# Two-layer hybrid trunk with grouped experts: router statistics from squared columns, per-token norm factors by GpSimd's power, down weights laid out by column halves

**Trace summary.** How to read it: one execution, slowest core, us unless ns; L and a number is a source line. 1 busy time by engine, 2 the same in 40 slices (tenths; PEclk the granted TensorE clock), 3 DMA queues, 4 the chain that set the end, 5 groups by cost and what they waited for, 6 DMA issues and landing times.

```text
span 1096.0 us, 14834 instructions
## 1 busy us (share of the span) xinstructions
PE 1022.6 (93%) x6006; PEld 692.0 (63%) x6006; DVE 501.4 (46%) x1141; ACT 303.3 (28%) x573; POOL 18.4 (2%) x14
## 2 busy tenths in 40 slices
PE   5999999999999999989989999999999999967676
PEld 3755668888787455535567556888888865533234
DVE  2134378786663333324231444985375344322224
ACT  3232213251403332313242212333331143211122
POOL 0000110000000000000000002000000000000000
PEclk9999999999999999979999999999999999988898
DMA  9982526585987879999996324655269579999993
GB/s 370 399 328 77 190 99 265 214 347 199 408 361 298 347 313 429 428 428 425 426 429 256 114 116 154 240 221 230 80 279 427 219 301 428 428 428 426 428 428 156
DMA packets 24252, 332.63 MB, mean 304 GB/s; under 512 B 2816, under 2 KB 3072, under 8 KB 4224
## 3 DMA queue, kind: packets, MB, share of 16 engines
q1 hardware_dynamic: 24192, 331.76, 73.6%
HBM read 330.70 MB, written 1.05 MB: 303 GB/s over the span
## 4 chain that ended last, share of the span: by engine, by line
PE 73%; DMA 18%; DVE 3%; SPq 2%; ACT 1%; POOL 1%; issue 1%; POOLq 0%; another core or an unknown queue 0%; DVEq 0%
PE pair L586 16%; PE pair L643 11%; DMA extra<-in_w_gu 8%; PE pair L735 8%; DMA extra<-in_w_down 7%; PE pair L914 7%; PE pair L880 5%; PE pair L932 4%; PE pair L942 4%; PE pair L609 3%; DMA ring<-in_w_in 3%; PE pair L817 3%; PE pair L850 3%; PE pair L652 2%; SPq L481 2%; PE pair L748 1%
## 5 line engine op out<-in xcount | busy, mean ns | idle before, releaser
L586 PE MATMUL pair<-hT,ring 128*128 128x256 f32 x832 | 182.0, 380 | 0.0
L586 PEld LDWEIGHTS pair<-hT,ring 128*128 128x128 f32 x832 | 157.6, 190 | 22.2 <-issue 1.0
L643 PE MATMUL pair<-ring,hT 128*128 128x512 f32 (+1 forms) x384 | 150.7, 549 | 0.0
L643 PEld LDWEIGHTS pair<-ring,hT 128*128 128x128 f32 x384 | 70.4, 190 | 69.9 <-issue 69.8
L914 PE MATMUL pair<-ring,qT 128*32 128x512 f32 x704 | 88.8, 645 | 15.4 <-DMA ring<-in_w_gu 15.4
L880 PEld LDWEIGHTS pair<-gate,hT 128*128 128x128 f32 x640 | 76.0, 195 | 19.8 <-issue 19.8
L1221 DVE SCALAR_TENSOR_TENSOR extra<-ring,cond,extra 128x512 f32<-128x512 f32 x112 | 84.2, 752 | 4.0
L880 PE MATMUL pair<-gate,hT 128*128 128x128 f32 x640 | 81.3, 282 | 0.7 <-DVE gate L1531 0.7
L914 PE MATMUL pair<-extra,qT 128*32 128x512 f32 x448 | 57.7, 646 | 19.2 <-DMA extra<-in_w_gu 19.2
L1593 DVE TENSOR_TENSOR gate<-pair,gate 128x256 f32<-128x256 f32 x18 | 7.6, 425 | 139.7 <-ACT gate L1152 139.7
L942 PEld LDWEIGHTS pair<-gate,bT 128*128 128x128 f32 x288 | 53.7, 191 | 22.6 <-issue 15.9
(11 more groups left out here) (289 smaller groups left out, 1253.2 us busy)
## 6 DMA issues: line engine op xcount, KB each, us to landing
ring<-in_w_gu SPq DMA_DIRECT2D x38, 2048.0 KB, 24.0
extra<-in_w_gu SPq DMA_DIRECT2D x26, 2048.0 KB, 28.3
ring<-in_w_ada SPq DMA_DIRECT2D x24, 2048.0 KB, 11.6
ring<-in_w_down SPq DMA_DIRECT2D x21, 2048.0 KB, 31.0
ring<-in_w_in SPq DMA_DIRECT2D x14, 2048.0 KB, 34.9
ring<-in_w_gates SPq DMA_DIRECT2D x12, 2048.0 KB, 7.5
extra<-in_w_down SPq DMA_DIRECT2D x11, 2048.0 KB, 20.4
ring<-in_w_branch SPq DMA_DIRECT2D x6, 2048.0 KB, 7.5
```

Of the source, the lines that this page charges most:

```text
L586: m = mm(dst[:, j * S:(j + 1) * S], w[:, k, j * P:(j + 1) * P], rhs[:, k, :], start=k == 0, stop=k == KD - 1)
L643: m = mm(dst[:, 512 * t:512 * t + n], hT[:, k, t * P:t * P + P], w[:, k, :], start=k == 0, stop=k == KD - 1)
```

**Timings so far.**

- device time, median of 3: 1096.65 us (1095.91 to 1099.49)
- the profiled execution: 1097.75 us, span 1096.0 us
- TensorE busy: 1022.6 us (93%)
- VectorE, ScalarE, GpSimd busy: 501.4, 303.3, 18.4 us
- chain that ended last: TensorE 73%, DMA 18%, VectorE 3%, ScalarE 1%, GpSimd 1%
- moved by DMA: 332.63 MB, 304 GB/s over the span
- granted TensorE clock, mean: 0.977

**Task.**

```python
def rms_norm(x, g):
    xf = x.astype(F32)
    y = xf * lax.rsqrt(jnp.mean(xf * xf, -1, keepdims=True) + NORM_EPS)
    return (y * g.astype(F32)).astype(x.dtype)
...
def moe_ffn(h, router_w, router_b, w_gate, w_up, w_down):
    bn, s_len, d = h.shape
    t = h.reshape(bn * s_len, d)
    affinity = jax.nn.sigmoid((t @ router_w).astype(F32))
    biased = (affinity + router_b.astype(F32)).reshape(-1, N_GROUPS, EXPERTS_PER_GROUP)
    group_score = jnp.sum(lax.top_k(biased, GROUP_SCORE_TOPK)[0], -1)
    best_group = jnp.argmax(group_score, -1)
    in_group = jnp.take_along_axis(biased, best_group[:, None, None], axis=1)[:, 0]
    _, local = lax.top_k(in_group, TOP_K)
    ...
    for e in range(N_EXPERTS):
        he = jax.nn.silu(t @ w_gate[e]) * (t @ w_up[e])
        y = y + combine[:, e:e + 1] * (he @ w_down[e])
    return y.reshape(bn, s_len, d)
...
    for l in range(DEPTH):
        ...
        h = rms_norm(x, norm_attn_g[l]) * (1.0 + scale1) + shift1
        x = x + gate1 * mixer_block(h, ...)
        h = rms_norm(x, norm_ffn_g[l]) * (1.0 + scale2) + shift2
        x = x + gate2 * moe_ffn(h, router_w, router_b, w_gate[l], w_up[l], w_down[l])
    return rms_norm(x, final_norm_g)
```

**Patch.**

1. Router stretch: the transposes of `xT` by tokens are no longer cut into `out1` but come after the logits. The squares are taken from `xT` itself by ScalarE, four of eight blocks are folded away by two additions on GpSimd, and TensorE sums the rest over partitions with a column of ones, so that each token's sum stands on its own partition. Its root's reciprocal is one `pow` with -0.5 on GpSimd, on 128x2 values, in place of ScalarE's square root and VectorE's reciprocal. `rowsT` is copied by VectorE. The contest of the four experts takes fewer VectorE operations.
2. The norm of the second layer and the final norm: sums by token as above, the same `pow` on 128x2 values, and TensorE spreads the result over the partitions by a product with the identity matrix.
3. The down weights lie by halves of the output columns, `dn0` the first 512 and `dn1` the last 512, each with the whole hidden width. The last group's loop stands by itself: its gathers come between its gate and up pieces, its `dn1` is fetched as two halves of 1 MB, and the scatter of the first column half stands ahead of the products of the last 1 MB.
4. ScalarE copies both halves of the down product, the second in two parts; VectorE copied the second half.

```diff
...
-        w_down=given["w_down"].reshape(DEPTH, NG, EG, FB, P, D).transpose(0, 1, 3, 4, 2, 5).reshape(DEPTH, NG, FB, P, SLOT))
+        w_down=given["w_down"].reshape(DEPTH, NG, EG, FB, P, 2, D // 2).transpose(0, 1, 5, 4, 3, 2, 6).reshape(DEPTH, NG, 2, P, SLOT))
...
                 wait_free(before)
+                if item[1:] == (NG - 1, "dn1"):
+
+                    for i in range(FB):
+                        half = slice(SLOT // FB * i, SLOT // FB * (i + 1))
+                        sp.dma_start(buffer(s)[:, half], source(item)[:, half]).then_inc(ev("last_landed" if i else f"landed{s}"), 16)
+                    return
...
+            def reciprocal_root(done):
+                nc.gpsimd.tensor_tensor(tokstat[:, 1, :], tokstat[:, 0, :], minus[:].broadcast_to([P, TT]), ALU.pow).then_inc(ev(done), 1)
+            gp.wait_ge(ev("minus_set"), 1)
             for l in range(DEPTH):
                 if l:
-                    filled(gp, l, "norm1")
+                    taken(gp, l, "norm1")
+                    reciprocal_root("norm_root")
...
+                gp.wait_ge(ev("early_squares"), 3 * l + 2)
+                nc.gpsimd.tensor_tensor(toksq[0][:, 0:2, :], toksq[0][:, 0:2, :], toksq[0][:, 2:4, :], ALU.add).then_inc(ev("four_summed"), 1)
+                gp.wait_ge(ev("four_summed"), l + 1)
+                gp.wait_ge(ev("early_squares"), 3 * l + 3)
+                nc.gpsimd.tensor_tensor(toksq[0][:, 0:2, :], toksq[0][:, 0:2, :], toksq[1][:, 0:2, :], ALU.add).then_inc(ev("six_summed"), 1)
+                taken(gp, l, "toksum")
+                reciprocal_root("tok_root")
+            gp.wait_ge(ev("var3"), 1)
+            reciprocal_root("norm_root")
...
+            def token_sums(dst, block, first=False, last=False):
+
+                for t in range(TT):
+                    m = mm(dst[:, t:t + 1], block[:, t * P:(t + 1) * P], ones[:, 0:1], start=first and t == 0, stop=last, skip_group_check=True)
+                return m
+
...
+            def spread(dst, n):
+
+                pe.wait_ge(ev("norm_root"), n)
+                for t in range(TT):
+                    m = mm(dst[:, t * P:(t + 1) * P], tokstat[:, 1, t:t + 1].broadcast_to([P, P]), ident, start=True, stop=True)
+                return m
...
-                for k in range(KD):
-                    if k % 2 == 0:
-                        pe.wait_ge(ev("squared1"), 4 * l + k // 2 + 1)
-                    m = mm(dst[:, 0:S], ones[:], squares[:, k, :], start=k == 0, stop=k == KD - 1)
-                m.then_inc(full_of(l, "norm1"), 1)
-                if l:
-                    keep_clock(psum[1][:, 0:256], 7)
+                    for k in range(KD):
+                        if k % 2 == 0:
+                            pe.wait_ge(ev("squared1"), k // 2 + 1)
+                        m = mm(dst[:, 0:S], ones[:], squares[:, k, :], start=k == 0, stop=k == KD - 1)
+                    m.then_inc(full_of(l, "norm1"), 1)
+                else:
+                    all_token_sums(dst, l).then_inc(full_of(l, "norm1"), 1)
+                    keep_clock(psum[1][:, 0:256], 5)
+                    spread(claim(l, "rstd"), l).then_inc(full_of(l, "rstd"), 1)
+                    keep_clock(psum[1][:, 0:256], 3)
                     pe.wait_ge(ev("scatter_added"), last * 4 + 3)
...
                 for j in range(4):
-                    if j == 2:
-                        pe.wait_ge(ev("rwg_ready"), l + 1)
-                        taken(pe, l, "out0")
-                        claim(l, "rrows")
-                        for t in range(TT):
-                            claim(l, f"xt{t}")
-                        router_rows(range(0, 4))
-                        by_token(range(0, 4))
                     for k in range(KD):
                         m = mm(dst[:, j * S:(j + 1) * S], w[:, k, j * P:(j + 1) * P], merged[:, k, :], start=k == 0, stop=k == KD - 1)
                     if j == 1:
                         m.then_inc(ev("half_out"), 1)
                 m.then_inc(full_of(l, "out1"), 1)
...
+                pe.wait_ge(ev("rwg_ready"), l + 1)
+                taken(pe, l, "out0")
+                router_rows(range(0, 4))
+                pe.wait_ge(ev("five_added"), l + 1)
+                router_rows((4, 5))
+                sums_of = claim(l, "toksum")
+                pe.wait_ge(ev("six_summed"), l + 1)
+                token_sums(sums_of, toksq[0][:, 0, :], first=True)
+                token_sums(sums_of, toksq[0][:, 1, :])
+                pe.wait_ge(ev("six_added"), l + 1)
+                router_rows((6,))
                 taken(pe, l, "out1")
-                router_rows(range(4, KD)).then_inc(full_of(l, "rrows"), 1)
-                by_token(range(4, KD))
+                router_rows((7,)).then_inc(full_of(l, "rrows"), 1)
+                pe.wait_ge(ev("late_squares"), 2 * l + 1)
+                token_sums(sums_of, toksq[1][:, 2, :])
+                pe.wait_ge(ev("late_squares"), 2 * l + 2)
+                token_sums(sums_of, toksq[1][:, 3, :], last=True).then_inc(full_of(l, "toksum"), 1)
                 dst = claim(l, "logits")
...
+                for t in range(TT):
+                    dst = claim(l, f"xt{t}")
+                    for k in range(KD):
+                        m = tr(dst[:, k * P:(k + 1) * P], xT[:, k, t * P:t * P + P], ident)
+                    m.then_inc(full_of(l, f"xt{t}"), 1)
                 idle = psum[2][:, 512:768]
-                keep_clock(idle, 4)
                 ada_columns(l, "colC", "adaC", 2, 64)
-                keep_clock(idle, 5)
+                keep_clock(idle, 3)
...
+                def down(g, half, fs=range(FB)):
+                    w = buffer(WHERE[(l, g, f"dn{half}")][0]).rearrange("p (f e n) -> p f e n", f=FB, e=EG)
+                    for f in fs:
+                        for e in range(EG):
+                            m = mm(psum[2][CAP * e:CAP * e + CAP, 512 * half:512 * half + 512], heT[:, f, CAP * e:CAP * e + CAP],
+                                   w[:, f, e, :], start=f == 0, stop=f == FB - 1)
+                    if FB - 1 in fs:
+                        m.then_inc(ev(READ[f"dn{half}"]), 1)
+
+                def scatter(half, v):
+                    for j in range(4):
+                        if half == 0 and j == 0:
+                            pe.wait_ge(ev("yslot0_ready"), v + 1)
+                        if half and j % 2 == 0:
+                            pe.wait_ge(ev("yslot1_ready"), 2 * v + (j // 2 + 1))
+                        m = mm(psum[3 - half][:, j * S:(j + 1) * S], yslot[:, (4 * half + j) * P:(4 * half + j + 1) * P],
+                               slotsT, start=True, stop=True)
+                        if j % 2:
...
+                with pe.Fori(start, last) as v:
+                    def gather_between(i):
+                        if i == 1:
+                            pe.wait_ge(ev("slots_ready"), v + l + 2)
+                        if i in (1, 2):
+                            gather(v + 1, i - 1)
+                    hidden(g, v, gather_between)
+                    turn_he(v)
+                    pe.wait_ge(ev("heT_ready"), v + 1)
+                    pe.wait_ge(ev("scatter_added"), v * 4 + 3)
+                    landed((l, g, "dn0"))
+                    down(g, 0)
+                    landed((l, g, "dn1"))
+                    down(g, 1, (0,))
+                    pe.wait_ge(ev("slotsT_ready"), v + 1)
+                    scatter(0, v)
+                    pe.wait_ge(ev("last_landed"), 16 * (l + 1))
+                    down(g, 1, (1,))
+                    scatter(1, v)
                 pe.wait_ge(ev("hg_act"), last + l + 1)
                 pe.wait_ge(ev("hg_dve"), last + l + 1)
                 pe.wait_ge(ev("scatter_added"), last * 4 + 1)
 
...
-                if k % 2 == 0:
-                    pe.wait_ge(ev("squared1"), 4 * DEPTH + k // 2 + 1)
-                m = mm(psum[0][:, 0:S], ones[:], squares[:, k, :], start=k == 0, stop=k == KD - 1)
-            m.then_inc(ev("final_sum"), 1)
+            all_token_sums(psum[0], DEPTH).then_inc(ev("final_sum"), 1)
+            spread(psum[1], DEPTH).then_inc(ev("final_spread"), 1)
...
-                def half_squares(half):
-                    for t in range(TT):
-                        if half:
-                            filled(ac, l, f"xt{t}")
-                        else:
-                            ac.wait_ge(ev("half_turned"), TT * l + t + 1)
-                        ins = act(unread[t][:, 512 * half:512 * half + 512], bank(l, f"xt{t}")[:, 512 * half:512 * half + 512], ACT.Square,
-                                  accum_out=tokstat[:, 3 * half, t:t + 1])
-                    return ins
-                half_squares(0)
-                act(spare_act[:], ones[:, 0:1], ACT.Sqrt)
-                filled(ac, l, "rrows")
-                act(rowsT, bank(l, "rrows")[:, 0:S], ACT.Copy).then_inc(taken_of(l, "rrows"), 1)
-                half_squares(1).then_inc(ev("tok_squared"), 1)
```

(98 more changed lines are left out.)

131 lines of the change are left out of this document (57 added, 74 removed).

**Forecast.** Among the experts the kernel waits for weights, a stream starting when the router stretch ends. 2 x 3.1 + 3.4 + 3.0 = 12.6 us, taken as 12, gave 1084.5 us, 8 times in 10 between 1079 and 1091.

**Effect.** The edit hardly moved the run time (-0.22%).

| | before | after |
|---|---|---|
| device time, median of 20 | 1097.33 us | 1095.18 us (1092.53 to 1099.74) |
| ratio after to before | | 0.9978, 95% interval 0.9968 to 0.9988 |
| the profiled execution, span | 1097.75 us, 1096.0 us | 1092.81 us, 1090.7 us |
| VectorE, GpSimd busy | 501.4, 18.4 us | 484.6, 26.3 us |
| TensorE busy | 1022.6 us | 1021.2 us |

The change made the kernel 2.4 us faster (1.3 to 3.5 us by the interval). I had forecast 12 us. The profiled execution after is one of the faster ones of its kernel (1092.81 us against a median of 1095.18 us), so the difference of the two traces as a whole is larger than the measured gain; stages have to be compared one by one.

The account below looks back on a forecast made before the run.

Parts of the forecast that it names:

- the end of the first layer's experts with the norm behind it: Between the layers: 3 us saved, with five clock-keeping matmuls standing ahead of the spread.
- the end of the kernel: Last expert stage and final norm: some 3.4 us saved together.
- That what the stretch saves reaches the end: Weight stream behind the router stretch, both layers: it starts when the stretch ends, so the saving arrives in full.
- Router stretch, 3.1 us a layer: Output projection to the experts' first gather: matmuls and transposes moved out, a shorter way to affinities, shorter contests; 3.1 us a layer.
- four router products and eight transposes: Middle of out1: these leave it, the transposes taking 1.09 us later on; about 1.5 us go.
- its four parts: Add to affinities, 5.5 us to about 4.3: adds 0.9, squares and sums 1.3, scaling and power 1.1, logits and sigmoid 0.8.
- squares and token sums: Router stretch behind the add: squares and four short sums take 1.3 us.
- The shorter contest of the experts: Router stretch on VectorE: shorter contests save 0.4 us.
- The squares' sum in the norms: End of each expert stage: 3.62 us, mostly behind the scatter, becomes about 1.1 us behind the last square.
- Root and reciprocal, 2.7 us to 1.5 us: Norms: reciprocal of 1.75 us, with root and scaling 2.7 us, becomes power and spread of about 1.5 us.
- Last group, 1.8 us a layer: Behind the last landing: half the second half down product and half the scatter move ahead, less a short wait; 1.8 us.
- The rival named in the prediction: All four places: power and handovers some 4 us each, thinner clock-keeping lowers TensorE's clock; about 1101 us; chance of slower 0.04.

**Why the prediction was wrong: 12 us forecast, 2.4 us measured.**

The forecast was 3.1 us for the router stretch of each layer (from the output projection to the first gather of the experts), 3 us for the end of the first layer's experts with the norm behind it, and 3.4 us for the end of the kernel. The measured gain is 2.4 us (1.3 to 3.5).

**Main cause.** Two things together. The larger one: the change frees less time on TensorE's in-order queue than was forecast. Stage by stage, with the stretches and the norm taken at the full clock, the traces show 6.8 us saved instead of 12.6 (4.4 us in the two stretches, 2.1 us in the last groups, nothing between the layers, 0.3 us at the end). The smaller one: part of what it frees is lost again where TensorE's clock falls to its lower level in or behind the new, thinner stretches; the traces have 2.2 us of that on average, which leaves 4.6 us, and in the kernels with new parts the executions with a low mean clock take longest. What lies between these 4.6 us and the measured 2.4 us is not shown stage by stage. Single parts put on the old kernel say the same: the new norms alone made it slower by 2.4 us (ratio 1.0022, interval 1.0008 to 1.0036), where a gain of 2.8 us had been expected of them (power and shorter sums, 1.6 us at the end and 1.2 us between the layers), and the new router stretch alone brought 1.2 us (0.9989, 0.9969 to 1.0009), where 6.2 us had been expected. Within the new kernel the loss by the norms is smaller or none: with the old norms put back it took 0.5 us less, give or take 2 us.

**That what the stretch saves reaches the end: right.** The transfers pause ahead of the second layer's experts before and after (DMA share 0.03 and 0.02) and run at a DMA share of 1.01 behind (427 and 428 GB/s). In the second layer the first gather came 4.1 us earlier after the change (882.59 against 886.71), and the visits among the landing waits came 4.1 us earlier too (the one at 1024.64 us at 1020.54). What was missing was not lost in the stream.

**Router stretch, 3.1 us a layer: the term was mis-sized.** At full clock the stretch went from 40.88 to 38.67 us, 2.2 us. 1.6 us of that come from the four router products and eight transposes that left the second half of the output projection, as forecast. Behind the add the forecast was 4.3 us to the affinities (its four parts, 0.9, 1.3, 1.1 and 0.8 us, add up to 4.1) and the trace shows 5.2 us, in the same parts 0.9, 2.6, 1.0 and 0.7. So one term was wrong: squares and token sums, put at 1.3 us, took 2.6 us, because TensorE spends 2.1 us on the two pairs of sums, one of them ahead of the last router products. The shorter contest of the experts gave 0.3 us of the 0.4 forecast. A token sum has one column to stream and still holds TensorE for 0.11 to 0.13 us a record. Beside each of these records the trace has the load of a block of 128 columns (32 loads in 3.76 us between the layers); that the load sets the pace is inferred from the two running side by side. The Trainium skill, TensorE: Matmul & The Clock Gate, section LDWEIGHTS (loading the stationary operand), says that the load takes the number of columns over 1.2, in nanoseconds, which for 128 columns gives an estimate of 107 ns. The trace agrees as to the size, with 32 records in 3.63 us, 113 ns each.

**The squares' sum in the norms, from 3.62 us behind the scatter to 1.1 us behind the last square: the step that failed outright.** It took for granted that the new sums would keep up with the squares and leave only the last pair. But in the old trace the sum began at 1083.75 and the scatter ended at 1083.92: the whole of it stands behind the scatter, held by TensorE's queue and not by the squares, and so does the new one. The new sums are 16 products of 128x128 weights where there were 8 products of 256 columns, two records each in both cases, and take 3.63 to 4.15 us. Behind the last square the old sum ended 1.9 us later (1085.50 to 1087.37) and the new one 2.2 us later (1080.46 to 1082.69), not 1.1. This step gains nothing. The rows of the kernel before, scatter and last square:

```profile
1080.22 3.70 PE L942 MATMUL pair<-gate,bT 128*128 128x256 f32 x16
...
1084.87 0.63 ACT L972 ACTIVATE extra<-xT 128x512 f32<-128x512 f32 x1 [0.23 <-DVE xT L1602]
```

and the last square and the sums after:

```profile
1078.72 3.97 PE L617 MATMUL pair<-ones,extra 128*128 128x1 f32 x32
...
1079.83 0.63 ACT L1058 ACTIVATE extra<-xT 128x512 f32<-128x512 f32 x1 [0.23 <-DVE xT L1696]
```

The forecast's two figures count from different points, too, so its 3.4 us at the end is not the sum of its own parts: 1.8 us for the last group and 1.2 us for root and reciprocal leave 0.4 us for the sums, where 3.62 less 1.1 would be 2.5.

**Root and reciprocal, 2.7 us to 1.5 us: half right.** The power is 0.70 us and its handovers about 0.1 us, as forecast. From the end of the sums to the factor's first use, the end of the kernel took 2.3 us in the new trace against 2.7 us before, with the spread at the lower clock (1.22 us, and so in 4 of 5 traces; 0.61 us at the full one). Between the layers nothing is gained at all: from the sums' end to the first use it is 2.7 us before (563.27 to 566.00) and after (561.33 to 564.08), because the factor, ready at 562.31, waits 1.1 us behind five clock-keeping matmuls, for which the forecast had taken off 0.4 us. The whole norm takes 7.40 us before and 7.42 us after, and 8.98 to 9.11 us in 3 of 5 traces with the new norm, where the clock fell. With the old norm it fell there in none of 4 traces.

**Last group, 1.8 us a layer: near in size, and wrong in mechanism in the first layer.** With the last group put back in the common loop the kernel took 2.9 us more (0.6 to 5.1), where 3.6 us had been forecast. But in the first layer a plain last group at full clock needs 204.0 to 204.1 us from gather to last scatter, the moved one 204.0 to 205.0 us, since TensorE now waits for the hidden values (0.96 and 0.67 us) that the gathers used to cover. The mean of all traces is 0.8 us better in the first layer (205.2 to 204.4), where the clock fell in 3 of 5 plain groups and no moved one, and 1.2 us in the second (198.0 to 196.7).

**The rival named in the prediction** (each power with its handovers some 4 us, and a lower clock from thinner clock-keeping) was half right: the power was cheap, the clock-keeping was not. Taking away the three clock-keeping matmuls that remained ahead of the last products of the stretch cost 2.1 us (0.0 to 4.2) and took the mean granted clock from 0.978 to 0.973, though they stand in the queue ahead of a product that the stretch waits for. The forecast's sum had no term for the clock.

**How sure the clock is.** In the four traces with the new stretch and all of its clock-keeping matmuls the lower clock shows in 3 of the 8 stretches, at 1.6 us each, and in four traces with the old one in none of 8. The mean granted clock of all executions is 0.980 for the kernel before, 0.981 with the column halves alone and 0.981 for the new kernel with the old norms, but 0.977 with the new norms alone, 0.978 with the new stretch alone and 0.978 for the new kernel. Within a kernel the clock and the time go together, but only where new parts are in it. The new stretch alone has a median of 1094.0 us in its 5 executions with a mean granted clock of 0.980 or more and 1100.0 us in the 6 with 0.977 or less; the new norms alone 1097.8 us (4) and 1101.6 us (6); the new kernel 1093.7 us (6) and 1096.5 us (8); the kernel before 1097.6 us (39) and 1097.8 us (8). So with its clock up the new stretch gains 3.6 us, near the 4.4 us of the stages, the new norms alone gain nothing, and the whole change 3.9 us. That the clock is the cause of these longer times, and not a sign of something else, is not shown by this. Why it falls in one execution and not in another of the same kernel isn't shown here. The Trainium skill, TensorE: Matmul & The Clock Gate, section A second HAM failure mode: psum-queue depth-cycling, tells of an engine that idles briefly between groups of matmuls so often that the clock goes back and forth. The trace without the three clock-keeping matmuls has one idle time of 1.10 us and the clock at 0.57 behind it, a fall behind a single wait and no going back and forth; for the token sums, which leave TensorE busy by the profile, no run here shows that idling is the cause.

**What stays open.** The means of the traces' stages, falls of the clock included, add up to 3.2 us saved in the two stretches, 2.1 us in the last groups, 0.3 us at the end and 1.0 us lost between the layers, 4.6 us in all. (The old norms are read here with the old last group; with the moved one they take 8.06 and 6.83 us, as TensorE then waits 0.4 us for the squares.) The measured 2.4 us, at most 3.5, is less, and the norms alone lose more by the time (2.4 us) than by the stages (0.7 us). The traces are one execution each, and most of them were faster than their kernel's median. The 3.9 us of the new kernel's executions with a high clock come nearer to the 4.6, so the remainder may be further falls of the clock in executions that were not traced, but where those fall is not shown.

**What to carry to other kernels.**

Do not price a product by its streamed columns alone: here 16 products of one column, each with its load of 128 columns, took 3.63 us at the full clock, and the 8 products of 256 columns that they replaced 3.62 us. Before counting an overlap, look whether the engine that is to overlap has a free place in its queue: "behind the scatter" and "beside the scatter" differ by the whole term. The same holds for matmuls that only keep the clock up: five of them held a short product back by 1.1 us, as much as the faster factor had saved. And when a change thins out what TensorE does in a stretch where the engines wait for one another, put the lower clock into the sum with a chance, from the stages' own records: 1.6 us at a time here, of the 2.2 us that the new stretch saves in a layer.

**What the runs showed of the hardware that was not expected.**

- GpSimd's power on 128x2 values takes 0.69 to 0.71 us in every trace, with handovers of 0.04 to 0.08 us on either side.
- Where the granted clock falls to the lower level, the rows show what it costs: four records of an unchanged product 1.92 us instead of 1.05 us, ten records of clock-keeping matmuls 3.51 instead of 2.40 us, the spread 1.22 instead of 0.61 us, 1.6 us for a stretch or a norm.
- In the 4 us ahead of such falls (340 to 344 and 872 to 876 us with the stretch alone) TensorE shows as busy throughout, with 37 and 36 records, and so it does in the same place of a trace in which the clock stayed up (35 records): the profile's rows did not tell the two apart.
